# Loads of the transposed x issued from ACT's queue, two tiles ahead of their use

## The chip, the core and the metric

The kernel runs on one core of a Trainium2 chip. The metric is the device time of one execution in microseconds (us), as the median of several runs. TensorE (PE in the rows) multiplies matrices, ACT (ScalarE) and DVE (VectorE) work on elements, POOL (GpSimd) moves blocks, and SP (SyncE) issues nearly all loads and stores. A load is issued by an engine's queue, carried out by the core's 16 DMA engines, and signalled by a semaphore that the engine that uses the data waits for.

## The reference, cut to what matters

One layer of a decoder: 256 tokens (SEQ) of 2048 features (D_MODEL). The part that the change touches is its very first product, the input projection of the normalized x:

```python
u = rms_norm(h, g_mix[i])
z = u @ w_in[i]
```

z feeds four token mixers (sparse attention, a state space model, pooling, retention), whose outputs are projected, gated and merged; then come an output projection, an MLP of width 8192, and a per-layer embedding gate:

```python
h = h + merged @ w_out[i]
v = rms_norm(h, g_mlp[i])
h = h + jnp.square(jax.nn.relu(v @ w_mlp_up[i])) @ w_mlp_down[i]
h = h + jax.nn.sigmoid(h @ w_ple_gate[i]) * (p[i] @ w_ple_proj[i])
return rms_norm(h, g_final)
```

All of it is in float32.

## The kernel before

All weights stream through a ring of four buffers, `raw`. A weight tile is 256 rows by 512 columns (512 KB); eight tiles (TPU = 8, the 2048 rows) make one group of 512 output columns. To keep the accuracy of float32, each operand is split into a high and a low part of the type float32r: ACT writes the high part of a weight tile (`whi`), DVE the low part (`wlo`, raw minus high), and TensorE sums three products (high by high, high by low, low by high) for both blocks of 128 tokens. When DVE has made the low part, it counts up `lo_done`, and the ring's buffer may be loaded anew: SP waits for that count before it issues the load of the tile four places further on. TensorE counts up `tile_used`, for which ACT waits before it overwrites `whi`.

The first group is written apart, since x has to be split too. x comes transposed (`xt`, 2048 features by 256 tokens) in eight pieces of 256 features (256 KB each). For each of the eight tiles j, SP issues the load of piece j of `xt` (L572) and then the two halves of weight tile j (`first_tile`, L564, 256 KB each); from tile 4 on the first of the two waits for `lo_done`. ACT, for each j, multiplies the piece with the norm's weights and rounds it (`x_high`, L1010, two activations of 128x256), and then makes the high parts of the two halves of the weights (`first_split`, L1003, 128x512 each). DVE makes the low parts of x (L1479) and of the weights (L1485). TensorE (`first_products`, L713, L716, L719) takes a half tile in three steps: high by high, x's low part, the weights' low part. A half tile in the text is one such set of six matmuls; there are 16 in the group. The division by the norm of x comes later, when a group's sums are copied out of PSUM.

Ahead of that, 16 matmuls on zeros run on TensorE (L700), and ACT issues one load of its own, the norm's weights `g_mix` (8 KB, L992), runs one small activation that brings its table load forward (L994), and waits for `g_mix` (`act.wait_ge(g_in, 16)`, L995). At the end of the first group SP issues four loads of x in its own layout (512 KB each, L580) between the weight tiles of the second group (`load_tile`, L391). From the second group on ACT splits a whole tile in one activation of 128x1024 (L401), DVE makes the low part in one operation (L408), and TensorE runs the three kinds of product at L425, L426 and L427.

Of the kernel before, what the change touches and what calls it, by code (L numbers as in the profile page):

```python
# [25 lines left out]
P = 128  # L26
D = 2048
S = 256
# [3 lines left out]
TK = 2  # L32
NCH = D // CW
TPU = KT // TK
# [112 lines left out]
def hybrid_layer(nc, a, out):  # L147
    ctx = ExitStack()
    with ctx:
# [63 lines left out]
        xt = r(KT, S)  # L213
# [105 lines left out]
        xt_in = [sem(f"xt_in{i}") for i in range(TPU)]  # L319
# [60 lines left out]
        def cols(w, r0, c0, width=C):  # L380

            rows = slice(r0, r0 + TK * P) if isinstance(r0, int) else bass.ds(r0, TK * P)
            cs = slice(c0, c0 + width) if isinstance(c0, int) else bass.ds(c0, width)
            return w[rows, cs].rearrange("(k p) n -> p k n", p=P)
# [171 lines left out]
        @block.sync  # L556
        def _(sp):
            def first_tile(j):

                if j >= RING:  # L560
                    sp.wait_ge(lo_done, j - RING + 1)
                for k in range(TK):
                    row = (j * TK + k) * P
                    sp.dma_start(raw[:, j % RING, k * C:(k + 1) * C], a["w_mix"][row:row + P, 0:C])\  # L564
                        .then_inc((raw_in if k else first_in)[j % RING], 16)

            for i in range(NZ):
                width = C if i < NZ - 1 else ZLAST
                for j in range(TPU):
                    if i == 0:  # L570

                        sp.dma_start(xt[:, TK * j:TK * (j + 1), :], cols(a["xt"], j * TK * P, 0, S))\  # L572
                            .then_inc(xt_in[j], 16)
                        first_tile(j)
                    else:
                        load_tile(sp, i, j, cols(a["w_mix"], j * TK * P, i * C, width), width)
                    if (i, j) in X_LOADS:
                        tt, half = divmod(X_LOADS.index((i, j)), 2)
                        c0 = half * (D // 2)
                        sp.dma_start(xin[:, tt, c0:c0 + D // 2], a["x"][tt * P:(tt + 1) * P, c0:c0 + D // 2])\  # L580
                            .then_inc(x_in[tt], 16)
                    if (i, j) == (1, 2):
                        sp.dma_start(s5p[:, :, :], a["s5p"]).then_inc(s5p_in, 16)
                    if i == 2 and j % 2 == 1:

                        if j == 1:
                            sp.wait_ge(x_lo, TPU)
                            sp.wait_ge(ssq_done, TT)
                        b = 4 * (j - 1)
                        sp.dma_start(w_cmp[:, b:b + 8, :], a["w_cmp"][:, b:b + 8, :]).then_inc(cmp_in, 16)  # L590
                if i == 1:
                    sp.dma_start(g_mlp[:, :], a["g_mlp"]).then_inc(const_in, 16)
                    sp.dma_start(s5_d[:, :], a["s5_d"]).then_inc(const_in, 16)
                if i == 2:
                    sp.dma_start(cmp_sel[:, :, :], a["cmp_sel"]).then_inc(sel_in, 16)
                if i == 8:
                    sp.wait_ge(sg["pool_lo"], 1)
                    sp.dma_start(s5_b[:, :, :, :], a["s5_b"]).then_inc(s5_b_in, 16)
                    sp.dma_start(s5_c[:, :, :, :], a["s5_c"]).then_inc(s5_in, 16)
                if i == 5:  # L600
                    sp.dma_start(p_raw[:, :, :], a["pt"].rearrange("(k p) t -> p k t", p=P)).then_inc(p_in, 16)
                if i == 3:
                    sp.dma_start(cmask[:, :, :, :], a["cmask"]).then_inc(mask_in, 16)
                    sp.dma_start(tri[:, :], a["tri"]).then_inc(mask_in, 16)
                    sp.dma_start(rot[:, :, :, :], a["rot"]).then_inc(rot_in, 16)
                    sp.dma_start(w_pool[:, :, :], a["w_pool"].rearrange("g c d -> c g d")).then_inc(pool_in, 16)
                    sp.dma_start(pool_s[:, :], a["pool_scale"]).then_inc(pool_in, 16)
                    sp.dma_start(pool_fix[:, :, :], a["pool_fix"]).then_inc(pool_in, 16)

            def gate_tile(t):  # L610

                i, j = t // TPU, t % TPU
                load_tile(sp, U_MG + i, j, cols(a["w_in"], j * TK * P, ZS + (i % 4) * D + (i // 4) * C))
                if j == LOADED and i:
                    gate_store(i - 1)

            def gate_store(i):
                sp.wait_ge(grp_free, 2 * (G_MG + i + 1))
                sp.dma_start(gate_mem[i], gstage[:, i % 2, :]).then_inc(gate_out[i % 2], 16)

            until = interleaved(gate_tile)
            until(A_HEAD[-1] + LOADED)

            sp.wait_ge(sg["sc_exp"], 4 * NH)
            sp.dma_start(decay[:, :, :], a["decay"]).then_inc(ret_in, 16)
            until(A_END)

            for j in range(TPU):
                if j < 4:
                    src = cols(a["w_glu"], (j % 2) * TK * P, (1 - j // 2) * C)  # L630
                else:
                    src = cols(a["w_pp"], 0, (j - 4) * C)
                load_tile(sp, U_GP, j, src)
            gate_store(4 * NCH - 1)

            def gate_load(n, b):
                sp.dma_start(gates[:, b, :], gate_mem[4 * n + b]).then_inc(gate_in[b], 16)

            for n in range(NCH):
                for j in range(TPU):  # L640
                    load_tile(sp, U_BR + n, j, cols(a["w_branch"], j * TK * P, n * C))
                    if n == 0 and j == 0:

                        for i in range(2):
                            sp.wait_ge(gate_out[i], 16 * 2 * NCH)
                        sp.wait_ge(sg["y5_lo"], 4)
                    if n == 0 and j < 4:
                        gate_load(0, j)

                    if n and j % 2 == 0:  # L650
                        sp.wait_ge(gate_used, 4 * (n - 1) + j // 2 + 1)
                        gate_load(n, j // 2)
            for n in range(NCH):
                for j in range(TPU):
                    m, kj = place(n, j)
                    load_tile(sp, U_WO + n, j, cols(a["w_out"], kj * TK * P, m * C))
                if n == 0:

                    sp.wait_ge(sg["merged_done"], NCH)
                    sp.dma_start(h[:, :, :], a["x"].rearrange("(t p) d -> p t d", p=P)).then_inc(h_in, 16)  # L660

            def mlp_loads(g, first):
                for n in range(2 * NCH):
                    for j in range(TPU):
                        m, kj = place_mlp(n, j, first)
                        src = cols(a["w_up"], kj * TK * P, g * D + m * C) if n < NCH else\
                            cols(a["w_down"], g * D + kj * TK * P, (m - NCH) * C)
                        load_tile(sp, g * (2 * NCH) + (U_FF + n), j, src)

            mlp_loads(0, True)  # L670
            with sp.Fori(1, NFG) as g:
                mlp_loads(g, False)
            sp.dma_start(g_fin[:, :], a["g_final"]).then_inc(fin_in, 16)
            for n in range(NCH):
                for j in range(TPU):
                    m, kj = place(n, j)
                    load_tile(sp, U_PG + n, j, cols(a["w_pg"], kj * TK * P, m * C))
            def store(tt, c0, c1):
                sp.dma_start(out[tt * P:(tt + 1) * P, c0:c1], h[:, tt, c0:c1]).then_inc(out_sem, 16)

            sp.wait_ge(out_act, 2)
            store(0, 0, 2 * C)
            sp.wait_ge(out_dve, 2)
            store(0, 2 * C, 4 * C)
            sp.wait_ge(out_act, 3)
            store(1, 0, C)
            sp.wait_ge(out_dve, 4)
            store(1, 2 * C, 4 * C)
            sp.wait_ge(out_act, 4)
            store(1, C, 2 * C)  # L690
            sp.wait_ge(out_sem, 16 * 5)
# [297 lines left out]
        @block.scalar  # L989
        def _(act):  # L990

            act.dma_start(g_mix[:, :], a["g_mix"]).then_inc(g_in, 16)  # L992
            act.wait_ge(zeros_done, 1)
            act.activation(rstd[:, 0, 0:1], z[:, 0, 0:1], ACT.Copy)  # L994
            act.wait_ge(g_in, 16)  # L995
# [22 lines left out]
                               scale=rstd[:, 0, 0:1]).then_inc(grp_free, 1)  # L1018

            for j in range(TPU):  # L1020
                x_high(j)
                first_split(j)
            def move_q(i):
# [1060 lines left out]
```

## Time and profile before

| | us |
|---|---|
| median of 3 runs (lowest, highest) | 1574.57 (1574.18, 1574.83) |
| the profiled execution | 1573.66 |
| its span, first to last instruction | 1571.8 |
| TensorE busy in the span | 1559.5 |
| DVE busy | 1072.9 |
| ACT busy | 925.7 |

The times of the trace count from the start of the span of that one execution. A row of the time line gives start, duration, engine, line, operation and tiles, and in square brackets how long the engine had been idle and who released it. A q behind an engine's name (SPq, ACTq) is its issuing of loads; PEld is TensorE's loading of its stationary operand. PEclk is the granted share of TensorE's full clock.

### The profile page before, as it was taken

The numbers are of one execution on the slowest core, as the hardware profiler recorded it, in microseconds if no ns is written. First come the engines' busy times: TensorE is split into PE (matmuls) and PEld (weight loads), VectorE is DVE, ScalarE is ACT, GpSimd is POOL, SyncE is SP. The second block draws the span as 40 slices with busy tenths as digits, with TensorE's granted clock in tenths as the row PEclk, the third lists the DMA queues.
The fourth block names the chain that finished last, engine by engine and source line by source line (L and its number), as shares of the span: only waits on it lengthen the run. The fifth ranks groups of instructions, "written<-read, shape, count | busy, mean of one in ns | idle before, by whom it ended". The sixth has DMA issues, their size and how long they took to land.

```text
span 1571.8 us, 19796 instructions
## 1 busy us (share of the span) xinstructions
PE 1559.5 (99%) x7184; PEld 1286.3 (82%) x7184; DVE 1072.9 (68%) x1286; ACT 925.7 (59%) x1373; POOL 145.8 (9%) x247
## 2 busy tenths in 40 slices
PE   9999999999999999999999999999999999999997
PEld 7888877878888888888888888888888888888887
DVE  6679988768989858986656555565455555656665
ACT  7574456655444555766687534773367535777754
POOL 0222376543000000000000000000000000000000
PEclk9999999999999999999999999999999999999999
DMA  9766667666776768876666666666666566666653
GB/s 324 262 201 190 177 187 223 190 206 177 215 208 205 207 203 296 288 252 220 196 178 203 199 196 187 199 188 198 193 188 197 192 196 188 192 198 194 220 195 127
DMA packets 164276, 324.25 MB, mean 206 GB/s; under 512 B 10976, under 2 KB 16096, under 8 KB 163808
## 3 DMA queue, kind: packets, MB, share of 16 engines
q1 hardware_dynamic: 164048, 323.14, 65.9%
q8 instruction: 51, 0.84, 0.2%
q14 instruction: 33, 0.27, 0.1%
q10 hardware_dynamic: 144, 0.01, 0.0%
HBM read 312.62 MB, written 10.49 MB: 206 GB/s over the span
## 4 chain that ended last, share of the span: by engine, by line
PE 94%; DVE 4%; DMA 1%; issue 0%; ACT 0%; SPq 0%; ACTq 0%; DVEq 0%
PE ps L425 30%; PE ps L427 30%; PE ps L426 30%; DVE sb L408 2%; PE ps L970 0%; PE ps L969 0%; PE ps L971 0%; PE ps L713 0%; DMA sb<-in_w_in 0%; PE ps L719 0%; PE ps L716 0%; PE ps L797 0%; PE ps L822 0%; DMA sb<-in_w_mix 0%; PE ps L873 0%
## 5 line engine op out<-in xcount | busy, mean ns | idle before, releaser
L408 DVE TENSOR_TENSOR sb<-sb,sb 128x1024 fp32r<-128x1024 f32 x552 | 676.4, 1230 | 409.0 <-ACT sb L401 403.5
L401 ACT ACTIVATE sb<-sb 128x1024 fp32r<-128x1024 f32 x552 | 581.9, 1057 | 524.0 <-PE ps L427 494.9
L425 PE MATMUL ps<-sb,sb 128*128 128x512 f32 (+1 forms) x2176 | 846.7, 389 | 1.7 <-DVE sb L408 1.7
L426 PE MATMUL ps<-sb,sb 128*128 128x512 f32 (+1 forms) x2176 | 843.8, 388 | 0.0
L427 PE MATMUL ps<-sb,sb 128*128 128x512 f32 (+1 forms) x2176 | 843.8, 388 | 0.0
L425 PEld LDWEIGHTS ps<-sb,sb 128*128 128x128 f32 x2176 | 408.4, 188 | 90.7 <-issue 6.1
L427 PEld LDWEIGHTS ps<-sb,sb 128*128 128x128 f32 x2176 | 408.4, 188 | 84.2
L426 PEld LDWEIGHTS ps<-sb,sb 128*128 128x128 f32 x2176 | 408.5, 188 | 83.1
L471 ACT ACTIVATE ps<-ps 32x256 f32<-32x256 f32 x464 | 162.8, 351 | 29.5 <-DVE ps L460 23.5
L1300 POOL TENSOR_TENSOR sb<-sb,sb 128x1 f32<-128x1 f32 x1 | 0.6, 557 | 1172.5 <-DVE sb L1965 1172.5
L497 POOL COPY sb<-sb 32x256 f32<-32x256 f32 (+1 forms) x112 | 74.0, 661 | 193.8 <-DVE sb L489 189.4
L517 POOL COPY sb<-sb 32x192 f32<-32x192 f32 x128 | 70.7, 552 | 49.2 <-PE ps L826 31.3
L460 DVE STREAM_TRANSPOSE ps<-sb 128x512 f32<-128x512 f32 x58 | 38.1, 702 | 0.2
L1869 DVE TENSOR_TENSOR sb<-sb 128x1024 f32<-128x1024 f32 x16 | 19.6, 1226 | 25.4 <-ACT sb L1196 25.4
L1196 ACT ACTIVATE sb<-ps,sb 128x512 f32<-128x512 f32 x32 | 20.2, 684 | 25.2 <-PE ps L427 25.2
L447 DVE TENSOR_TENSOR sb<-ps,sb 128x1024 fp32r<-128x1024 f32 x25 | 30.4, 1217 | 0.0
L1706 DVE TENSOR_TENSOR_SCAN sb<-sb,sb 128x128 f32<-128x128 f32 x64 | 29.0, 453 | 1.7
L1836 DVE TENSOR_TENSOR sb<-ps,sb 128x1024 f32<-128x1024 f32 x20 | 24.5, 1225 | 8.2 <-PE ps L427 8.2
L1082 ACT ACTIVATE sb<-ps,sb 128x512 f32<-128x512 f32 x32 | 20.3, 684 | 13.8 <-PE ps L427 13.7
L438 ACT ACTIVATE sb<-ps 128x1024 fp32r<-128x1024 f32 x25 | 25.7, 1028 | 0.6
L1822 DVE TENSOR_TENSOR sb<-sb 128x1024 f32<-128x1024 f32 x12 | 14.7, 1226 | 2.9 <-DVE sb L1819 2.9
L1109 ACT ACTIVATE sb<-ps,sb 128x256 f32<-128x256 f32 (+1 forms) x32 | 13.0, 419 | 5.7 <-DVE sb L1623 5.7
(237 smaller groups left out, 596.4 us busy)
## 6 DMA issues: line engine op xcount, KB each, us to landing
sb<-in_w_in SPq DMA_DIRECT2D x128, 512.0 KB, 3.8
sb<-in_w_up SPq DMA_DIRECT2D x128, 512.0 KB, 3.8
sb<-in_w_down SPq DMA_DIRECT2D x128, 512.0 KB, 4.3
sb<-in_w_mix SPq DMA_DIRECT2D x56, 512.0 KB, 4.3
sb<-in_w_branch SPq DMA_DIRECT2D x32, 512.0 KB, 5.3
sb<-in_w_out SPq DMA_DIRECT2D x32, 512.0 KB, 4.5
sb<-in_w_pg SPq DMA_DIRECT2D x32, 512.0 KB, 4.3
gate_mem<-sb SPq DMA_DIRECT2D x16, 512.0 KB, 5.1
```

Source lines behind the costliest of these rows:

```text
L401: act.activation(whi[:, j % RING, :], raw[:, j % RING, :], ACT.Copy).then_inc(hi_done, 1)
L408: eng.tensor_tensor(wlo[:, j % RING, :], raw[:, j % RING, :], whi[:, j % RING, :].bitcast(F32), ALU.subtract).then_inc(lo_done, 1)
L425: pe.matmul(o, xh, w_h, start=first and k == 0, stop=False)
L426: pe.matmul(o, xh, w_l, start=False, stop=False)
L427: mm = pe.matmul(o, xl, w_h, start=False, stop=last and k == TK - 1)
L438: act.activation(dst.rearrange("p k t -> p (k t)"), aux[par][:, :], ACT.Copy).then_inc(tp_hi, 1)
L447: v.tensor_tensor(dst.rearrange("p k t -> p (k t)"), aux[par][:, :], hi.rearrange("p k t -> p (k t)").bitcast(F32), ALU.subtract).then_inc ...
L460: ins = v.transpose(dst, src(tt).rearrange("p (k r m) -> p k r m", k=4, r=4))
L471: ins = act.activation(dst, src, ACT.Copy)
L497: ins = gp.tensor_copy(dst[32 * r:32 * r + 32, :, :, 32 * q:32 * q + 32], lane_strips(n, blocks)[32 * q:32 * q + 32, r])
L517: ins = gp.tensor_copy(dst[32 * r:32 * r + 32, :, 32 * q:32 * q + 32], src[32 * q:32 * q + 32, r])
L1706: link(v.tensor_tensor_scan(dst[:, i, hf, :], r_, src[:, i, hf * TH:(hf + 1) * TH], init, ALU.mult, ALU.add))
```

## The change

The load of piece j of `xt` moves from SP's queue to ACT's. ACT issues pieces 0 and 1 at its very start, piece 0 ahead of its load of `g_mix` and piece 1 behind it, both ahead of L994. In the loop over the eight tiles it issues piece j + 2 ahead of its work on tile j. SP's loop keeps the weights and, from the end of the first group, the loads of x and of the constants. Buffers, semaphores and the waits of the consumers are the same.

```diff
                 for j in range(TPU):
                     if i == 0:
 
-                        sp.dma_start(xt[:, TK * j:TK * (j + 1), :], cols(a["xt"], j * TK * P, 0, S))\
-                            .then_inc(xt_in[j], 16)
                         first_tile(j)
...
         @block.scalar
         def _(act):
 
+            def x_load(j):
+
+                act.dma_start(xt[:, TK * j:TK * (j + 1), :], cols(a["xt"], j * TK * P, 0, S)).then_inc(xt_in[j], 16)
+
+            x_load(0)
             act.dma_start(g_mix[:, :], a["g_mix"]).then_inc(g_in, 16)
+            x_load(1)
             act.wait_ge(zeros_done, 1)
             act.activation(rstd[:, 0, 0:1], z[:, 0, 0:1], ACT.Copy)
             act.wait_ge(g_in, 16)
...
             for j in range(TPU):
+                if j + 2 < TPU:
+                    x_load(j + 2)
                 x_high(j)
                 first_split(j)
```

## Rows read from the trace of the kernel before

**Rows 1.** The page's first lines: the span, and TensorE's busy time in it.
```profile
span 1571.8 us, 19796 instructions
...
PE 1559.5 (99%) x7184; PEld 1286.3 (82%) x7184; DVE 1072.9 (68%) x1286; ACT 925.7 (59%) x1373; POOL 145.8 (9%) x247
```

**Rows 2.** Busy time in three stretches: us, busy us of each engine, granted clock, DMA.
```profile
core 0: us, PE busy (x) PEld busy (x) DVE busy (x) ACT busy (x) POOL busy (x), PEclk, DMA share, GB/s
0.00:5.29 5.29, 3.58 (x16) 3.42 (x17) 0.63 (x2) 2.91 (x5) 0.44 (x6) 1.00 0.61 178
5.29:10.70 5.41, 4.61 (x18) 3.15 (x19) 3.64 (x8) 3.58 (x8) 0.00 (x0) 1.00 1.01 370
10.70:28.40 17.70, 17.70 (x79) 14.64 (x78) 14.13 (x26) 13.14 (x24) 0.00 (x0) 1.00 1.05 387
```

**Rows 3.** Waits of TensorE: who waited for whom, us in total, times, longest.
```profile
PE ps L425 <- DVE sb L408: 1.7, 1, 1.7
PE ps L713 <- ACT sb L1003: 1.5, 2, 0.8
```

**Rows 4.** Chain that ended last, first 12 us: start, us, what.
```profile
1.76 5.17 DMA sb<-in_w_mix
...
6.96 0.64 ACT sb L1003
```

**Rows 5.** Time line, from the start to the first product.
```profile
0.75 0.43 ACTq L992 DMA_DIRECT2D sb<-in_g_mix  x1
...
0.75 0.44 SPq L572 DMA_DIRECT2D sb<-in_xt  x1
...
1.01 3.58 PE L700 MATMUL ps<-sb 128*128 128x128 f32 x16 [1.01 <-POOL sb L1286]
1.21 1.28 ACT L994 ACT_TABLE_LOAD   x1 [1.21 <-PEq L2077]
1.25 0.94 SPq L564 DMA_DIRECT2D sb<-in_w_mix  x2
...
3.72 0.91 ACT L1010 ACTIVATE sb<-sb,sb 128x256 fp32r<-128x256 f32 x2 [1.01 <-DMA sb<-in_xt]
...
5.29 0.70 PE L713 MATMUL ps<-sb,sb 128*128 128x512 f32 x2 [0.70 <-ACT sb L1003]
```

**Rows 6.** Time line, 5 to 11 us: a long issue, three starts of half tiles.
```profile
5.16 0.65 SPq L572 DMA_DIRECT2D sb<-in_xt  x1
...
7.73 0.70 PE L713 MATMUL ps<-sb,sb 128*128 128x512 f32 x2 [0.80 <-ACT sb L1003]
...
9.23 0.70 PE L713 MATMUL ps<-sb,sb 128*128 128x512 f32 x2
...
10.71 0.62 PE L713 MATMUL ps<-sb,sb 128*128 128x512 f32 x2
```

**Rows 7.** Chain that ended last, around the later wait.
```profile
125.10 1.07 ACT sb L401
...
200.62 0.47 PE ps L425
```

**Rows 8.** Time line of ACT: tile 3, and the start of tile 4.
```profile
11.83 0.92 ACT L1010 ACTIVATE sb<-sb,sb 128x256 fp32r<-128x256 f32 x2
12.65 1.18 ACT L1003 ACTIVATE sb<-sb 128x512 fp32r<-128x512 f32 x2
13.94 0.91 ACT L1010 ACTIVATE sb<-sb,sb 128x256 fp32r<-128x256 f32 x2
```

**Rows 9.** Time line: the first tile of the second group on ACT, DVE, TensorE.
```profile
24.25 1.06 ACT L401 ACTIVATE sb<-sb 128x1024 fp32r<-128x1024 f32 x1 [1.99 <-DMA sb<-in_w_mix]
...
25.34 1.22 DVE L408 TENSOR_TENSOR sb<-sb,sb 128x1024 fp32r<-128x1024 f32 x1 [2.04 <-ACT sb L401]
...
28.41 0.39 PE L425 MATMUL ps<-sb,sb 128*128 128x512 f32 x1
```

**Rows 10.** One line's instructions: issues of the first group's weights, ns min/median/max.
```profile
L564 SPq DMA_DIRECT2D sb<-in_w_mix x16: 328/433/829, 1.2 to 15.3; - x16
```

## What I predict, and how

> **What bounds the kernel now.** I read the page's busy shares first: TensorE is busy for 1559.5 of 1571.8 us [rows 1], so only about 12 us of the whole run could be won by anything that doesn't shorten TensorE's own work. The table by stretches says where those 12 us lie [rows 2]: from 10.70 to 28.40 TensorE is busy for all of 17.70 us, while the first 5.29 us hold warm-up work alone and the next 5.41 us hold 4.61 us of matmuls. The change touches the loads of the first group of eight weight tiles, which is this stretch and no other. TensorE's waits [rows 3] name two gaps in it, 1.5 us together, behind ACT's split of the weights (L1003), and one later wait of 1.7 us behind DVE. The chain that ended last [rows 4] runs from the load of the second half of weight tile 0 (issued at 1.76, 5.17 us to its landing) over ACT's split at 6.96 into the matmuls. The loads of xt are not its long link.
>
> How far is this stretch from an unbroken one? From 10.70 to 28.40 lie the last 13 of the 16 half tiles of the first group, so a half tile costs TensorE 17.70 / 13 = 1.36 us. The first product starts at 5.29 [rows 5], the second half tile at 7.73, the third at 9.23, the fourth at 10.71 [rows 6]. Unbroken, the fourth would start at 5.29 + 3 x 1.36 = 9.37; so 1.34 us are lost: 7.73 - 6.65 = 1.08 in front of the second half tile, 0.14 and 0.12 in front of the next two. After that TensorE waits once more, for 1.7 us, far behind this stretch. So the start of the fourth half tile, **10.71 us, is the number that the change moves**. What it gains or loses there reaches the end about one to one: the one wait left further on lies on the chain too, entered from TensorE through ACT at 125.10 and left into TensorE at 200.62 [rows 7].
>
> **What the change removes.** Eight issues on SP's queue. One costs about 0.49 us from issue to issue (0.75 to 1.25, rows 5). So SP can issue the first half of tile 0 at 0.75 instead of 1.25, the second half at 1.25 instead of 1.76. Later issues of weights from tile 4 on wait for DVE to free a ring buffer, and that stays.
>
> But an issue is not a landing. While the first group streams, ACT takes up its tiles 11.83 and 13.94 us, 2.11 us apart [rows 8], and one tile is three transfers of 256 KB (one of xt, two of weights): 786 KB in 2.11 us is 373 GB/s, or 0.70 us a transfer, and the DMA engines stand at a share of 1.05 in that stretch [rows 2]. They are full already. Taking xt off SP's queue adds no bandwidth; it only lets other bytes go first. The trace of before has no second busy queue (ACT's one load there is the 8 KB of g_mix), so how the engines share between two isn't shown. Bounds: from SP's transfers keeping all the rate that they need (nothing lost to xt) to equal shares, in which every transfer of one queue pays for one of the other.
>
> **What it adds, on ACT.** Eight issues. Three of them, xt 0, g_mix, xt 1, now stand ahead of the table load, which starts at 1.21 behind one issue [rows 5]; it would start at 0.75 + 3 x 0.49 = 2.22 and end with its 1.28 us at 3.50, and L994's copy then ends at 3.7, just when xt 0 lands today (3.72). So this costs nothing as long as xt 0 isn't earlier. g_mix is now second in ACT's queue and its issue 0.49 later, so it lands about with xt 0; ACT waits for it, then issues xt 2, and only then scales tile 0. That puts 0.49 us in front of the first product: ACT starts tile 0 at 4.21 if xt 0 still lands at 3.72, and at 4.91 if xt 0 shares the engines evenly with the first half of the weights (0.70 later). The first product follows 5.29 - 3.72 = 1.57 us behind: at **5.78 to 6.48** in place of 5.29.
>
> By itself that is a loss of 0.49 to 1.19 us, but 1.08 us of gap stand right behind it and cover it. The second half tile starts when TensorE is through the first (7.14 to 7.84) and when its weights are split, 0.80 us after they land (6.93 to 7.73). They land at 6.44 when SP's head start of 0.49 us is all that counts, and at 6.93 + 0.70 = 7.63 when xt 1 takes its share ahead of them; so they allow 7.24 to 8.43. The second half tile hence starts at **7.24 to 8.43**, against 7.73: a gain of 0.49 to a loss of 0.70. I take 7.9, a quarter of the way from today's 7.73 to the upper end: near today's because the bytes that must have come by then are the same three transfers, and only the order and part of xt 1 are new. The 0.14 and 0.12 us behind it I leave. **Sum: +0.2 us**, bounds -0.5 and +0.7; if the two small gaps go as well, -0.75.
>
> The later xt issues (xt 3 to xt 7, one in each tile) cost ACT between nothing (its sequencer is through with them while the last activation still runs) and 0.49 us a tile. ACT's work in a tile is 0.92 + 1.18 = 2.10 us [rows 8]; with 0.49 it is 2.59, still under TensorE's 2 x 1.36 = 2.72. So ACT no longer runs ahead as fast, but TensorE doesn't wait. The next group has cover too: its first tile is split by ACT at 24.25, by DVE from 25.34 to 26.56, and TensorE takes it at 28.41 [rows 9], 1.85 us later. At 2.59 us a tile ACT is through with tile 7 some 6 x 0.49 = 2.9 us later than now at most, of which it now waits 1.99 for the load; the 0.9 left fit into the 1.85.
>
> Speaking against the change, the Trainium skill ("DMA: Bandwidth & Descriptors", section "Issuing engines are not separate DMA queues") says that loads from several queues run on the same DMA engines and that only the issue time is saved; section "Queues, rings and completion order" adds that each engine takes turns between queues. By this the upper bound, +0.7, would be nearer than the lower. The share of 1.05 agrees that the engines are full; no run here shows the turns.
>
> **The rivals.** (1) **SP's head start counts in full**: the weights of tile 0 come 0.49 us earlier, xt gives way, the gap of 1.08 us goes into the later start. The fourth half tile starts at 9.96 to 10.2: -0.5 to -0.75, so 1573.9. For it: the chain begins at exactly this load [rows 4]. Against: its 5.17 us are ten times its issue, and rate, not issue, sets them.
> (2) **ACT becomes the pace of the first group**, the case on the slow side. Not every issue of SP takes 0.43: the xt issue at 5.16 took 0.65 [rows 6], and the longest of the weights' 0.83, beside a median of 0.43 [rows 10]. On SP that stalls nobody; on ACT it stands between two tiles. At 2.10 + 0.65 and 0.05 between issues = 2.80 us a tile ACT is slower than TensorE's 2.72, and the six issues in the loop cost 6 x 0.08 = 0.5 on top of +0.2: 1575.3. At 0.83 it is 2.98 a tile, 6 x 0.26 = 1.6: 1576.4. It decides from an issue above 2.72 - 2.10 = 0.62 us that doesn't overlap with an activation. Against it: the median issue is well below that.
> (3) **TensorE's clock falls in a longer gap at the start.** Warm-up matmuls end at 4.59 and the first product starts 0.70 us later; the granted clock is 1.00 there and in every stretch read [rows 2, 5]. With the first product at 6.48 the gap is 1.9 us, longer than any that the trace shows at full clock there. At 1.2 in place of 2.4 GHz a tile would take 5.44 in place of 2.72 us; two tiles at that cost 5.4, which gives about 1580. The Trainium skill ("TensorE: Matmul & The Clock Gate", "Part 1: The HAM clock gate (the "warmup" mystery)") says that an idle TensorE falls back to the lower clock; this trace shows no fall.
> (4) That the change does nothing, because the weights of tile 0 wait for the same bytes in another order, gives 1574.6 and lies inside the forecast.
>
> **How the numbers follow.** The profiled execution took 1573.66 us, 1.86 more than its span, and lies 0.9 below the median of the runs, 1574.57 (1574.18 to 1574.83); differences in span are added to the median. Forecast, with (4): 1574.57 + 0.2 = **1574.8**, chance 0.60. Rival (1) 0.25, (2) 0.11, (3) 0.04. The range reaches from 1574.57 - 0.75 less the 0.4 by which a lowest run lies below the median (1573.4), a little more as two small gaps may go too, to (2) with its worst issues: **1573.2 to 1576.3**. A measurement of this kernel can tell about 0.2% from no change, 3.1 us. A gain of that size isn't there: the whole loss after the first product is 1.34 us. A loss of that size needs (3). So faster 0.01, same 0.95, slower 0.04.
>
> **What the profile of the changed kernel would show.** The first product between 5.8 and 6.5, later than now, with ACT's first scaling behind the issue of xt 2; the gap in front of the second half tile shorter than 1.08 us; the fourth half tile between 10.0 and 11.4; TensorE busy without a break from there to 28 us plus the shift; ACT's tiles up to 2.6 us apart. Rival (1) shows as a fourth half tile before 10.3, (2) as TensorE waiting for L1003 in tiles 2 to 7, (3) as a granted clock under 1.00 in the first 15 us. The prediction is wrong if TensorE waits at the head of the second group, or if the two queues' loads land in another order than these bounds allow, above all if xt 0 lands after 4.5 us.

## The result, and the profile after

| | before | after |
|---|---|---|
| median of 20 runs each on the same chip, us | 1574.01 | 1576.24 |
| lowest to highest, us | 1572.08 to 1574.86 | 1575.52 to 1577.45 |
| ratio with its 95% interval | | 1.0017 (1.0010 to 1.0023) |
| profiled execution, us | 1573.66 | 1576.62 |
| its span, us | 1571.8 | 1574.8 |

The changed kernel is slower by 2.2 us. The interval excludes 1, so this is a loss and not "no change", though it is below the 3.1 us that the prediction gave as what a measurement can tell. The profiled executions differ by 3.0 us in span. The page's first lines of after, beside [rows 1]:

```profile
span 1574.8 us, 19795 instructions
PE 1560.7 (99%) x7184; PEld 1287.8 (82%) x7184; DVE 1071.9 (68%) x1286; ACT 924.7 (59%) x1373; POOL 145.8 (9%) x247
```

TensorE has 1.2 us more busy time for the same 7184 matmuls, so some of them ran longer; the rest of the 3.0 us is idle time. The table by stretches, in the first two stretches of [rows 2] and one more (columns as there):

```profile
0.00:5.29 5.29, 3.60 (x16) 3.41 (x16) 0.00 (x0) 1.49 (x2) 0.44 (x6) 1.00 0.67 198
5.29:10.70 5.41, 3.13 (x8) 2.49 (x9) 3.76 (x8) 3.78 (x8) 0.00 (x0) 0.72 1.06 378
...
7.57:11.00 3.43, 3.43 (x8) 2.68 (x9) 3.43 (x7) 2.21 (x5) 0.00 (x0) 0.52 1.07 372
```

From 5.29 to 10.70 TensorE ran 8 matmuls where it ran 18, and the granted clock in that stretch is 0.72 where it was 1.00. From 7.57, when its first product starts, to 11.00 the clock is 0.52 of 2.4 GHz, the lower level of 1.2 GHz nearly throughout. The DMA engines are as full as before (1.06), so no bandwidth was lost; the order of the bytes is what changed. The chain that ended last, at its head, beside [rows 4]:

```profile
1.26 4.29 DMA sb<-in_g_mix
...
5.58 0.37 ACTq L992
...
6.00 0.91 ACT sb L1014 x2
```

The long link is no longer a half weight tile but `g_mix`, 8 KB: issued at 1.26, landed at 5.55. ACT waits for it, then issues xt 2 (0.37 us), and only then scales tile 0. Issues and their time to landing (KB each, us), in narrow windows of the start and at 5.6 us:

```profile
sb<-in_w_mix SPq DMA_DIRECT2D x1, 256.0 KB, 3.3
sb<-in_xt ACTq DMA_DIRECT2D x1, 256.0 KB, 3.9
...
sb<-in_w_mix SPq DMA_DIRECT2D x1, 256.0 KB, 4.2
sb<-in_g_mix ACTq DMA_DIRECT2D x1, 8.0 KB, 4.3
...
sb<-in_xt ACTq DMA_DIRECT2D x1, 256.0 KB, 5.4
```

With the issues at 0.75 (first half of tile 0), 0.76 (xt 0), 1.19 (second half) and 1.26 (`g_mix`) they land at 4.00, 4.70, 5.38 and 5.55: one after the other in the order of issue, over both queues, about 0.70 apart for 256 KB. (The next loads keep this order only roughly: xt 1, issued at 1.78, lands at 7.57, and the second half of tile 1, issued at 2.14, at 7.55.) The last row is xt 2, issued at 5.58: 5.4 us, behind everything that SP had issued for its ring by then. The packets show it too (queue: packets, MB, share of 16 engines). From 7.6, when xt 1 has landed, to 9.0 SP's queue (q1) moves 295 packets and ACT's (q10) one:

```profile
q1 hardware_dynamic: 295, 0.54, 104.2%
q10 hardware_dynamic: 1, 0.00, 0.2%
```

The time line of after, beside [rows 5, 6]:

```profile
7.57 1.08 PE L711 MATMUL ps<-sb,sb 128*128 128x512 f32 x2 [2.97 <-ACT sb L1007]
...
8.45 1.05 PE L714 MATMUL ps<-sb,sb 128*128 128x512 f32 x2
...
10.16 1.05 PE L711 MATMUL ps<-sb,sb 128*128 128x512 f32 x2
...
11.02 0.51 ACT L1014 ACTIVATE sb<-sb,sb 128x256 fp32r<-128x256 f32 x1 [1.23 <-DMA sb<-in_xt]
...
11.99 0.62 PE L711 MATMUL ps<-sb,sb 128*128 128x512 f32 x2
...
12.88 0.90 ACT L1014 ACTIVATE sb<-sb,sb 128x256 fp32r<-128x256 f32 x2
...
13.35 0.62 PE L711 MATMUL ps<-sb,sb 128*128 128x512 f32 x2
...
13.68 0.62 ACT L1007 ACTIVATE sb<-sb 128x512 fp32r<-128x512 f32 x1
...
13.85 0.37 ACTq L992 DMA_DIRECT2D sb<-in_xt  x1
...
14.72 0.90 ACT L1014 ACTIVATE sb<-sb,sb 128x256 fp32r<-128x256 f32 x2
```

The first product starts at 7.57, 2.28 later than at 5.29. TensorE has then been idle for 2.97 us, and its pairs of matmuls start 0.85 to 0.88 apart (7.57, 8.45), where 0.45 is usual; by 11.99 a pair's duration is back from 1.05 to 0.62. Ahead of the gap TensorE had reached full speed: the last four warm-up matmuls take 0.88 us together, where four at low speed take 1.06 (the row of g_first below).

```profile
3.73 0.88 PE L698 MATMUL ps<-sb 128*128 128x128 f32 x4
```

So in this execution the clock rose near the end of the warm-up and fell again at the first product. Half tiles start at 7.57, 10.16, 11.99 and 13.35, in place of 5.29, 7.73, 9.23 and 10.71.

So the fourth half tile, the number that the prediction looks at, moved by **2.64 us**. It splits in two. At full clock and unbroken it would start three half tiles behind the first, 7.57 + 3 x 1.36 = 11.65; so 0.94 is the later start less the gaps that were there before, and 13.35 - 11.65 = 1.70 is the lower clock. TensorE's wait at about 200 us, 2.2 in place of 1.7 [rows 3], adds 0.42. Its row among TensorE's waits:

```profile
PE ps L425 <- DVE sb L408: 2.2, 1, 2.2
```

2.64 + 0.42 = 3.06, against 3.0 of span. The same holds in other kernels: in ten profiles (before, after, and the eight below that leave this later wait in its place) the time from the fourth half tile to the end of that wait, less the wait, is 188.16 to 188.18 us. The wait itself is 1.1 to 2.4 us long in the ten, so these 0.42 need not be the change's. Whatever the first group loses goes through one to one.

### The profile page after: what moved, and what is told of

The parts are those of the page before. It is cut to its first block, busy times and chain, and to the rows that moved or that the text cites. A ratio compares the mean times of both kernels' runs of the same rounds, so it can differ in the third digit from the quotient of the medians.

```text
span 1574.8 us, 19795 instructions
## 1 busy us (share of the span) xinstructions
PE 1560.7 (99%) x7184; PEld 1287.8 (82%) x7184; DVE 1071.9 (68%) x1286; ACT 924.7 (59%) x1373; POOL 145.8 (9%) x247
## 3 DMA queue, kind: packets, MB, share of 16 engines
q10 hardware_dynamic: 2320, 2.11, 0.4%
## 4 chain that ended last, share of the span: by engine, by line
PE 94%; DVE 4%; DMA 1%; issue 0%; ACT 0%; ACTq 0%; SPq 0%; DVEq 0%
PE ps L425 30%; PE ps L426 30%; PE ps L427 30%; DVE sb L408 2%; PE ps L711 1%; PE ps L714 0%; PE ps L717 0%; PE ps L968 0%; PE ps L967 0%; PE ps L969 0%; DMA sb<-in_w_in 0%; PE ps L795 0%; PE ps L820 0%; PE ps L871 0%; DMA sb<-in_g_mix 0%
```

## Experiments

The theory after the result: the loads of both queues are served about in the order of issue, so ACT's start waits for bytes that are issued ahead of `g_mix` on the other queue (0.9 us), and TensorE then meets the lower clock (1.7 us). The main rival: the eight issues on ACT are what costs, as in the prediction's rival (2).

Each kernel was timed 11 times beside before on its own chip, and the ratios are to that. Before's median there was 1574.10 for g_late, g_first, x0_on_sp and warm_longer; 1573.36 for before_cool, before_warm, w0_on_act and w0_on_act_warm; 1573.05 for s5_later, s5_later_change, s5_later_x0 and s5_later_w0; 1574.02 for s5_later_change_warm and s5_later_warm. Before's own runs reach from 1571.4 to 1575.3, so a single profile need not stand for the median.

### Which load, and which queue

**g_late**: the kernel before, no load of xt on ACT; only `g_mix` comes late.

```diff
                         first_tile(j)
+                        if j == 0:
+                            sp.dma_start(g_mix[:, :], a["g_mix"]).then_inc(g_in, 16)
...
-            act.dma_start(g_mix[:, :], a["g_mix"]).then_inc(g_in, 16)
```

> The kernel before with one thing changed: g_mix is issued from SP's queue behind piece 0 of xt and both halves of weight tile 0, no xt load on ACT. Theory (order of issue): 8 KB behind 768 KB land at 5.5 to 7.0 instead of 2.9, ACT starts then instead of at 3.72, the first product comes at 7.1 to 8.6, TensorE's gap is 2.5 to 4 us and its clock falls: 2 to 4 us slower than before, with not one load on ACT. Rival (ACT's issues): without loads on ACT's queue nothing is lost beyond the gap that is there: within 0.7 us of before.

Measured: 1576.38 us, ratio 1.0018 (1.0009 to 1.0027), the same loss as the change. Its time line:

```profile
6.10 0.91 ACT L1011 ACTIVATE sb<-sb,sb 128x256 fp32r<-128x256 f32 x2 [3.85 <-DMA sb<-in_g_mix]
7.67 0.70 PE L715 MATMUL ps<-sb,sb 128*128 128x512 f32 x2 [2.88 <-ACT sb L1004]
...
13.46 0.62 PE L715 MATMUL ps<-sb,sb 128*128 128x512 f32 x2
```

Issued at 2.23 behind 768 KB, the 8 KB land 3.8 us later; ACT starts at 6.10, the first product at 7.67, the fourth half tile at 13.46: the picture of after (6.00, 7.57, 13.35) without a single issue of xt on ACT. The low speed starts a little later here, behind a first pair of 0.70. A late `g_mix` is enough for the whole loss.

**g_first**: the changed kernel with `g_mix` issued first.

```diff
-            x_load(0)
             act.dma_start(g_mix[:, :], a["g_mix"]).then_inc(g_in, 16)
+            x_load(0)
             x_load(1)
```

> The changed kernel with ACT's first two issues swapped: g_mix ahead of piece 0 of xt. Theory (order of issue): the loads of both queues land in the order in which they were issued, so g_mix, third in that order with 8 KB (issued 1.26, landed 5.55 behind three transfers of 256 KB), lands by about 3.3; piece 0 of xt, issued 0.5 us later, lands third, at about 5.4 instead of 4.70. ACT starts at 5.4 instead of 6.00 and the first product comes at about 6.9 instead of 7.57: 0.6 us won, and up to 1.7 us more if TensorE's clock doesn't fall in a gap of 2.3 instead of 2.97 us. Rival (xt 0 late): it is piece 0's landing behind the weights that costs, and g_mix costs little: then the first product comes no earlier than 7.5, the time stays as in the changed kernel. Rival (ACT's issues): eight issues on ACT cost the time, wherever they stand: no difference to the changed kernel.

Measured: 1575.27 us (1573.55 to 1578.72), ratio 1.0007 (0.9998 to 1.0016). By the medians that is 1.2 above before, where the change is 2.2 above; the interval also holds no loss. The profiled execution is the highest of its runs, 1578.72, and shows the course at its worst. Now xt 0 is the late one, as the time line shows:

```profile
3.73 1.06 PE L698 MATMUL ps<-sb 128*128 128x128 f32 x4
...
5.53 0.51 ACT L1014 ACTIVATE sb<-sb,sb 128x256 fp32r<-128x256 f32 x1 [1.82 <-DMA sb<-in_xt]
7.10 1.19 PE L711 MATMUL ps<-sb,sb 128*128 128x512 f32 x2 [2.31 <-ACT sb L1007]
...
8.95 1.05 PE L717 MATMUL ps<-sb,sb 128*128 128x512 f32 x2
9.80 1.05 PE L711 MATMUL ps<-sb,sb 128*128 128x512 f32 x2
```

Issued at 1.21, behind both halves of tile 0, xt 0 lands at 5.51. The first product comes 0.47 earlier than in after, but the products again run at low speed: pairs start 0.85 apart (8.95, 9.80) and take 1.05. Here the clock didn't fall in the gap of 2.31 us: the last four warm-up matmuls take 1.06 us, as all before them, so it hadn't risen yet. Moving `g_mix` back mends about half by the medians, and not surely that: what must be first is both, `g_mix` and xt 0.

**x0_on_sp**: the changed kernel, with xt 0 alone back on SP ahead of the weights; ACT issues `g_mix`, xt 1 and the rest.

```diff
+                        if j == 0:
+                            sp.dma_start(xt[:, 0:TK, :], cols(a["xt"], 0, 0, S)).then_inc(xt_in[0], 16)
                         first_tile(j)
...
-            x_load(0)
             act.dma_start(g_mix[:, :], a["g_mix"]).then_inc(g_in, 16)
```

> The changed kernel with piece 0 of xt put back on SP's queue ahead of tile 0's weights, and g_mix first on ACT's; pieces 1 to 7 stay on ACT. Theory (order of issue): piece 0 and g_mix are the first two issued and land at about 3.5 and 3.0 as before the change; first product at 5.3 to 5.8, no fall of the clock, the second half of tile 0's weights lands no later than 6.9: fourth half tile at 9.9 to 10.8, time from 0.8 us below to 0.1 above before. Rival (ACT's issues): seven of the eight issues are still on ACT, so most of the 2.2 to 2.7 us of the change stays.

Measured: 1573.22 us (1572.57 to 1575.36), ratio 1.0000 (0.9991 to 1.0009). Its time line:

```profile
5.96 0.70 PE L713 MATMUL ps<-sb,sb 128*128 128x512 f32 x2 [1.48 <-ACT sb L1008]
...
10.13 0.62 PE L713 MATMUL ps<-sb,sb 128*128 128x512 f32 x2
```

Seven of the eight issues are still ACT's, and the loss is gone. The first product is 0.67 later than in before because xt 1, issued on ACT at 1.22, runs beside the first half of tile 0, issued on SP at 1.25: they land at 5.35 and 5.17, where in before that half lands at 4.29; the fourth half tile is even 0.58 earlier, as the gaps behind it are closed. ACT's issues as such are refuted as the cause.

### The clock's part

**warm_longer**: the changed kernel with 24 warm-up matmuls in place of 16 (`WARM = 3`), so that TensorE is busy for longer ahead of the same late first product.

> The changed kernel with half as many warm-up matmuls on zeros again in front (24 in place of 16 in the trace), which end at about 6.4 instead of 4.60; loads and waits are as in the changed kernel. Theory (clock): the first product still comes at 7.57, the gap in front of it is 1.2 instead of 2.97 us, the granted clock stays at 1.00 from 7.57 to 11.0 (0.52 in the changed kernel), and the fourth half tile starts at about 11.7 to 11.9 instead of 13.35: 1.5 to 1.7 us faster than the changed kernel, 1.0 to 1.3 slower than before. Rival (loads alone): the half tiles after the first product wait for loads and splits as well, and the clock only fills that time: the fourth half tile then starts within 0.4 us of 13.35.

Measured: 1574.51 us (1574.10 to 1576.71), ratio 1.0007 (0.9998 to 1.0016): 0.4 above before on its chip, where the change is 2.2 above, so by the medians 1.8 of the loss are gone. Its time line:

```profile
7.49 0.70 PE L711 MATMUL ps<-sb,sb 128*128 128x512 f32 x2 [1.04 <-ACT sb L1007]
...
11.72 0.61 PE L711 MATMUL ps<-sb,sb 128*128 128x512 f32 x2
```

The first product is as late as in after (7.49), the pairs run at full speed (0.70), and the fourth half tile starts at 11.72, near the 11.65 that the sum above gives at full clock. So 1.6 of the 2.64 us are the clock. The longer warm-up does two things at once, it gives the clock longer to rise and makes the gap shorter; this run doesn't tell them apart.

**before_cool**: the kernel before with 8 warm-up matmuls (`WARM = 1`): no load moves, only the warm-up ends earlier and the gap grows.

> The kernel before with half the warm-up matmuls (8 in place of 16 in the trace, ending at about 2.8), loads and waits as before: a gap of about 2.5 us in front of the first product with no load later than before. Theory (clock): the gap alone makes the clock fall, the first half tiles take about 2.5 us in place of 1.36, of which the 1.34 us of gaps that are there absorb a part: fourth half tile at 11.5 to 13 instead of 10.71, 1 to 2 us slower than before, which is the larger part of what the change cost. Rival (the clock follows the loads, not the gap): 1.00 throughout and no difference.

Measured: 1574.52 us (1573.17 to 1575.00) beside 1573.36 for before, ratio 1.0002 (0.9993 to 1.0011). Its time line:

```profile
5.29 1.19 PE L713 MATMUL ps<-sb,sb 128*128 128x512 f32 x2 [2.21 <-ACT sb L1003]
...
11.67 0.62 PE L713 MATMUL ps<-sb,sb 128*128 128x512 f32 x2
```

The first product is where it was (5.29), its pair takes 1.19 in place of 0.70, and the fourth half tile comes 0.96 later than in before's profile. The time alone wouldn't carry this, since its interval holds 1; the trace does. All eight warm-up matmuls run at low speed in it, 0.21 us apart, and so do the products up to 10.0: it shows what low speed costs without a late load, but not that the gap makes the clock fall.

**before_warm**: the other way, 18 warm-up matmuls, which close the gap.

> The kernel before with one more warm-up matmul (18 in place of 16 in the trace, ending at about 5.05 instead of 4.6), loads as before. If the clock falls in some executions of the kernel before too, its median is lower by 0.5 to 1.5 us and its runs lie closer together; if it never falls there, as its profile shows, no difference.

Measured: 1573.04 us (1572.35 to 1575.43), ratio 0.9999 (0.9990 to 1.0008): inconclusive as a time. Its time line holds a surprise:

```profile
1.01 4.21 PE L700 MATMUL ps<-sb 128*128 128x128 f32 x18 [1.01 <-POOL sb L1286]
...
5.30 1.19 PE L713 MATMUL ps<-sb,sb 128*128 128x512 f32 x2
```

There is no gap (5.22 to 5.30), and yet the first pair takes 1.19 us. All 18 warm-up matmuls run at low speed here, 0.21 us apart, and the low speed is over by 7.0, with TensorE at work since 1.01. So nothing fell: the clock rose later than in after, where it was up before 4.6.

### Is an earlier tile 0 worth anything?

**w0_on_act**: the one gain that the change could have had, the first weights earlier, without its cost: before, with the first half of tile 0 issued from ACT behind `g_mix`.

```diff
-                for k in range(TK):
+                for k in range(TK) if j else [1]:
...
             act.dma_start(g_mix[:, :], a["g_mix"]).then_inc(g_in, 16)
+            act.dma_start(raw[:, 0, 0:C], a["w_mix"][0:P, 0:C]).then_inc(first_in[0], 16)
```

> The kernel before with one load moved: the first half of weight tile 0 is issued from ACT's queue right behind g_mix (at about 1.2), so SP issues piece 0 of xt at 0.75, the second half of tile 0 at 1.25, piece 1 at 1.7; all xt stays on SP. Theory (order of issue): what is needed first is issued first and 0.5 us closer together; piece 0 and g_mix land as before (3.6 and 2.9), the two halves of the weights at about 4.4 and 5.0 (6.93 for the second one before), first product at about 5.3 with no gap of 1.08 behind it; fourth half tile at 9.4 to 9.8 instead of 10.71, so 0.9 to 1.3 us faster than before. Rival (the 1.08 us gap is a slow transfer that comes wherever the second half stands): the second half still lands at 6.5 or later, and the time stays within 0.5 us of before.

Measured: 1574.78 us (1572.67 to 1575.44) beside 1573.36, ratio 1.0005 (0.9996 to 1.0014). A miss: 0.9 to 1.3 faster was expected. The start of the fourth half tile in its time line:

```profile
9.92 0.62 PE L713 MATMUL ps<-sb,sb 128*128 128x512 f32 x2
```

The later wait, among TensorE's waits:

```profile
PE ps L425 <- DVE sb L408: 2.4, 1, 2.4
```

And the stretch behind that wait, in the columns of [rows 2]:

```profile
200.00:205.00 5.00, 4.54 (x16) 3.29 (x18) 4.60 (x5) 4.61 (x7) 4.83 (x5) 0.70 0.70 188
```

The fourth half tile did gain (9.92, 0.79 earlier than before's). But the wait at 200 us is 2.4 here and not 1.7, and the granted clock behind it is 0.70, which costs some 1.6 us more: the part of the span behind that wait is 1372.7 here and 1371.1 to 1371.2 in the profiles without such a fall. In this execution, what the start gained was lost there.

**w0_on_act_warm** is the same with 18 warm-up matmuls.

> The same with one more warm-up matmul (18 in place of 16 in the trace), which ends at about 5.05, shortly ahead of the first product. If some executions of the kernel lose time because TensorE's clock falls after the gap in front of the first product, these go, and the median is another 0.5 us or so lower and the highest run with it; if the spread of the runs has another cause, no difference to the run without it.

Measured: 1573.09 us (1572.53 to 1575.25), ratio 1.0002 (0.9993 to 1.0011); its profile has the wait at 1.69, a fourth half tile at 10.33 and no fall. This pair shows that the later wait, with the clock behind it, spreads the times by as much as the effects in question.

### The later wait taken away

In before's chain, ahead of the wait at 200 us, SP issues the two constants of the state space mixer (512 KB each, L598 and L599) just ahead of the weights that TensorE needs next:

```profile
190.10 0.47 SPq L598
...
191.09 7.05 DMA sb<-in_w_in
...
198.15 1.07 ACT sb L401
```

**s5_later**: before, with these two loads behind the fourth of the gate's tiles.

```diff
-                if i == 8:
-                    sp.wait_ge(sg["pool_lo"], 1)
-                    sp.dma_start(s5_b[:, :, :, :], a["s5_b"]).then_inc(s5_b_in, 16)
-                    sp.dma_start(s5_c[:, :, :, :], a["s5_c"]).then_inc(s5_in, 16)
...
             until = interleaved(gate_tile)
+            until(4)
+            sp.wait_ge(sg["pool_lo"], 1)
+            sp.dma_start(s5_b[:, :, :, :], a["s5_b"]).then_inc(s5_b_in, 16)
+            sp.dma_start(s5_c[:, :, :, :], a["s5_c"]).then_inc(s5_in, 16)
```

> The kernel before with the two loads of the S5 constants (512 KB each, issued at 190 us just ahead of the first weight tile of the merge gates) moved behind the fourth of those tiles. In all ten profiles so far TensorE takes up its first merge-gate tile at the start of the first group's fourth half tile + 188.16 us + its wait there (1.1 to 2.4 us), and in two of the ten the clock falls behind that wait and the rest takes 1.6 us longer. Theory: the wait is the weight tile's place behind 1 MB of constants; with the constants behind it the wait goes to under 0.5 us, no clock falls there, and the time is 1.2 to 2.5 us below before, with a spread under 1.5 us. Rival (DVE's chain ahead of it sets the wait): wait still over 1 us, no difference.

Measured: 1570.80 us (1570.54 to 1572.82), ratio 0.9987 (0.9978 to 0.9996): 2.25 us faster than before, as expected, though the spread of 2.3 was to be below 1.5. All that is left of TensorE's waits:

```profile
PE ps L700 <- POOL sb L1286: 1.0, 1, 1.0
PE ps L713 <- ACT sb L1003: 0.6, 1, 0.6
```

The fourth half tile in its time line:

```profile
9.82 0.62 PE L713 MATMUL ps<-sb,sb 128*128 128x512 f32 x2
```

The wait at 200 us is gone altogether. Up to there the program is before's, and its fourth half tile starts at 9.82, not 10.71: the second half of tile 0's weights doesn't land at the same time in every execution. In the five profiles with before's order of loads (before, before_cool, before_warm, s5_later, s5_later_warm) it lands at 6.93, 6.27, 5.92, 6.04 and 6.53; the one that the prediction was made from is the latest.

**s5_later_change** and **s5_later_change_warm** are the changed kernel with the same move, the second with 24 warm-up matmuls as well.

> The changed kernel (loads of xt on ACT) with the S5 constants moved in the same way. This is the change again without the later wait's scatter: the difference to the kernel before with the constants moved should be the 2.64 us by which the fourth half tile starts later, within 0.4 us. Rival (part of the change's cost arises further on, at the later wait, which grew from 1.73 to 2.15): the difference shrinks by 0.4 or more.

> The changed kernel with the S5 constants moved and 24 in place of 16 warm-up matmuls. Theory (most of the change's cost is the clock behind the long gap): first product at about 7.5 as in the change, full speed from there, fourth half tile at about 11.7 instead of 13.35 to 14.56: 1.5 to 3 us below the changed kernel with the constants moved, in one cluster of runs, and 1.5 to 2.5 above the kernel before with the constants moved, which is then the price of the late loads alone. Rival (the clock falls whatever the gap is): no difference.

Measured: 1574.90 us (1574.14 to 1575.45) and 1572.72 us (1572.53 to 1574.27). First product and fourth half tile in the time line of s5_later_change:

```profile
7.49 1.19 PE L711 MATMUL ps<-sb,sb 128*128 128x512 f32 x2 [2.70 <-ACT sb L1007]
...
14.56 0.63 PE L711 MATMUL ps<-sb,sb 128*128 128x512 f32 x2
```

The fourth half tile of s5_later_change_warm, whose first product starts as late, at 7.53:

```profile
11.74 0.61 PE L711 MATMUL ps<-sb,sb 128*128 128x512 f32 x2
```

Without the later wait, the change costs 1574.90 - 1570.80 = **4.1 us**, more than the 2.64 expected, and no run of the one reaches a run of the other. The warmed version splits it: 1572.72 - 1570.80 = 1.92 us for the late loads, at full clock throughout (11.74 - 9.82 = 1.92 in the traces too), and 1574.90 - 1572.72 = 2.18 us for the clock. The warmed version ran on another chip than the other two; beside s5_later_warm below, on the same chip, it is 1572.72 - 1570.84 = 1.88 slower. In the traces the clock's part is larger, 14.56 - 11.74 = 2.82: the profiled execution of s5_later_change is the highest of its runs, 1575.45, and its clock had not risen when the products began (a first pair of 1.19, and pairs 0.85 apart up to 13.6). That the change costs 4.1 here and 2.2 between the two kernels thus has two parts that traces show, the slow landing in before's profile (10.71 against 9.82) and a longer low speed than in after's. The rest would be executions of before that lose time at a low clock behind the later wait; before's own profile shows none, so that isn't shown.

**s5_later_x0** and **s5_later_w0** put the move into x0_on_sp and w0_on_act, to see whether any of the rearrangements beats before's order of loads once the disturbance is gone.

> Piece 0 of xt on SP, g_mix first on ACT and the other pieces of xt behind it, and the S5 constants moved. Theory: fourth half tile at about 10.1 instead of 10.71, no later wait: 0.2 to 0.8 us below the kernel before with the constants moved, 1.5 to 3 below before.

> All xt on SP, the first half of weight tile 0 on ACT behind g_mix, and the S5 constants moved. Theory: fourth half tile at about 9.9 instead of 10.71: 0.4 to 1.0 us below the kernel before with the constants moved, the lowest of all kernels here.

Measured: 1571.65 us (1571.17 to 1573.02) and 1573.05 us (1570.72 to 1573.85). Both miss: neither is below s5_later. The profiled run of the first is its highest; its time line:

```profile
6.07 1.19 PE L713 MATMUL ps<-sb,sb 128*128 128x512 f32 x2 [1.28 <-ACT sb L1008]
```

Here a gap of 1.28 us is followed by low speed, up to 10.1; the warm-up, too, was at low speed to its end. In the profile of s5_later_w0 a gap of 1.23 isn't followed by it (fourth half tile at 10.21), but its runs fall into two groups, five from 1570.72 to 1571.55 and six from 1573.05 to 1573.85. A clock that is low at the first products in some executions would give that; the slower group has no profile, so it isn't shown.

**s5_later_warm**: s5_later with 18 warm-up matmuls, which close the gap ahead of the first product.

> The kernel before with the S5 constants moved and 18 in place of 16 warm-up matmuls (gap in front of the first product under 0.4 us). Its sister without the two ran in two clusters, 7 runs at 1570.5 to 1570.9 and 4 at 1572.3 to 1572.8. If the second cluster is TensorE's clock falling in the gap at the start, it goes; if it falls also without a gap, or the cluster has another cause, it stays in some 4 of 11 runs.

Measured: 1570.84 us (1570.47 to 1571.15), ratio 0.9982 (0.9973 to 0.9991). The median is s5_later's, but all eleven runs lie within 0.7 us: the higher runs are gone. The low clock at the start is not gone with them: the profiled execution has its first pairs at low speed up to 7.0, but there the wait for the second half of tile 0 (landed at 6.53) takes up most of it, and the fourth half tile starts at 10.31. It is the steadiest version, 3.2 us faster than before; its median is 5.4 below after's.

## Why the prediction was wrong

It forecast no change, with 0.04 for slower by more than can be measured, and a sum of +0.2; the measured loss is 2.2. That 1576.24 still lies inside the range, just below its end of 1576.3, is luck: that end was the price of rival (2), which didn't happen. The first part held: TensorE's gaps, the fourth half tile as the meter, and its going to the end one to one (188.16 to 188.18 in ten profiles).

**The step that failed first** is the clause that `g_mix` "lands about with xt 0", which puts its wait behind the other loads at nothing. `g_mix` was second on ACT, but fourth of all, and in after the loads land about in the order of issue over both queues: it came 0.85 behind xt 0. The upper bound, in which every transfer of one queue pays for one of the other, was applied to xt 0 and not to `g_mix`, which by it pays for the second half of tile 0 as well. From before's rows either reckoning gives the same: xt 0, first of all, was there at 3.72 [rows 5], a transfer is 0.70, so the third lands at about 3.72 + 1.40 = 5.12, `g_mix` just behind, and with the issue of xt 2 ACT starts at about 5.6; measured 6.00, against "4.21 to 4.91". The first product came at 7.57, against 5.78 to 6.48. The warning that xt 0 after 4.5 us would make the prediction wrong came true (4.70), but it was `g_mix`, landing 0.85 later, that ACT waited for last.

Here the prediction had weighed the Trainium skill ("DMA: Bandwidth & Descriptors", section "Queues, rings and completion order"): engines take turns between queues. The traces show turns in one place and none in another. In after, from 7.6 to 9.0, SP's queue moves 295 packets and ACT's one, though xt 2 had been issued on ACT at 5.58: no turns. In g_first xt 2 was issued at 3.75, and from 7.5 to 10.0 the two queues move 341 and 324 packets, about one for one:

```profile
q1 hardware_dynamic: 341, 0.63, 69.8%
q10 hardware_dynamic: 324, 0.32, 37.2%
```

Which of the two a load meets stays open. The Trainium skill ("DMA: Bandwidth & Descriptors", section "Issuing engines are not separate DMA queues") was cited for this, that issuing from a second engine saves issue time alone. The trace agrees: the engines were as full as before (1.06), and the second half of tile 0 was issued at 1.19 and not at 1.76.

**The gap of 1.08 us as cover** was right as a mechanism and too small. It was also in part an accident of the profiled execution: in s5_later, with the same loads, the second half tile starts at 6.90 behind a first product at 5.41, which leaves a gap of 6.90 - 5.41 - 1.36 = 0.13. The second half of tile 0's weights did land earlier, at 5.38, below even the best case of 6.44, and warm_longer shows the gap gone (7.49, 8.96, 10.35, 11.72). But the later start took 2.28 where the sum had 0.49 to 1.19.

**Rival (1)**, the head start in full, happened on SP's side and brought nothing, since `g_mix` and not the weights set the start. **Rival (2)**, ACT as the pace, is refuted: in after ACT takes up its tiles at 12.88 and 14.72, 1.84 apart where it was 2.11 [rows 8], with the issue of an xt load at 13.85 while the activation at 13.68 runs. Its issues in the loop cost nothing. Where xt 2 came late (a wait of 1.23 us at 11.02), ACT caught up without TensorE waiting. **The head of the second group** held, as the prediction had it.

**Rival (3)**, the clock, was the right mechanism with the wrong chance and size. It was put at 0.04 and 5.4 us for a gap of 1.9; the gap became 2.97, because of the late loads, and the low clock cost 1.70 by the trace, 1.8 by warm_longer and 2.18 by s5_later_change_warm, as the low speed lasted some 3.4 us, not two whole tiles. The Trainium skill ("TensorE: Matmul & The Clock Gate", "Part 1: The HAM clock gate (the "warmup" mystery)") says that an idle TensorE falls back to the lower clock. After's trace agrees: full speed at the end of the warm-up, and 0.52 granted behind 2.97 us of idling. The rival left out the second way to a low clock, that it hasn't risen when the products start; the reading of 1.00 "in every stretch read" hid it, since the warm-up itself runs at low speed for most of its time (16 matmuls in 3.58 us [rows 5], 0.22 each, where the last ones of x0_on_sp start 0.11 apart). The two failures weren't independent: a later first product met the lower clock, and the sum should have priced them together.

## What to carry to other kernels

Before a load is moved to another engine's queue, write down the order of issue over all queues, and add up the bytes ahead of each load that something waits for; a small load behind big ones landed with the big ones here. A second queue saved issue time here and nothing else, and issue time was not what the first product waited for. A delay ahead of TensorE's first product should be priced with the clock: cover the gap with warm-up matmuls, enough of them that their own pace shows the full speed, or count some 2 us more. Before a gap in one profile is counted as cover, a second profile should show it too.

## What the runs showed that was not expected

- **A small load waits for the large ones of both queues.** 8 KB took 2.2 to 3.0 us when issued first and 3.8 to 4.3 us behind 768 KB, whether these were on its own queue (g_late) or two thirds of them on the other (after).
- **More often the clock had not risen than fallen.** Of sixteen profiles, eight show low speed at the first products. In two of them it fell: after and g_late, where the clock was up near the end of the warm-up or at the first pair. In six the warm-up matmuls run at low speed to the last and the first pair takes 1.19: before_cool, before_warm, g_first, s5_later_change, s5_later_warm, s5_later_x0. With 16 warm-up matmuls, ended by 4.8, the clock was up ahead of their end in four of ten profiles, by the first product in three more, and not yet in three. Why the rise comes so differently is open.
- **The record of the clock can miss it.** In g_first, from 7.10 to 10.00, the granted clock is given as 1.00, though pairs start 0.85 apart there (8.95, 9.80 in its time line above). The trace's first entry for the clock is the rise, at 13.25 there and at 4.25 in before, and the column counts the time ahead of it as 1.00. The durations of the matmuls are the safer witness. The stretch, in the columns of [rows 2]:

```profile
7.10:10.00 2.90, 2.90 (x7) 2.32 (x8) 2.66 (x6) 2.32 (x5) 0.00 (x0) 1.00 1.06 379
```

- **A wait of about 2 us in mid-kernel can cost twice.** The one at 200 us was 1.1 to 2.4 us long; in two of ten profiles (w0_on_act at 2.39, g_first at 1.79) the speed behind it was low, for 1.6 us more, in the others not (after at 2.15). Moving 1 MB of constants behind a few weight tiles removed both.
